# Idle transposes of the identity in the routing stage of a two-layer decoder step

**Profile.** One profiled execution on the slowest core, in us unless ns is written; L12 is line 12 of the kernel. 1 busy time (PEld: TensorE's weight loads), 2 busy tenths in 40 slices (PEclk: granted clock), 3 DMA queues, 4 the chain that ended last, 5 costly groups with the idle time before them and its releaser, 6 DMA issues. The chain is left out here.

```text
span 2381.7 us, 35809 instructions
## 1 busy us (share of the span) xinstructions
PE 2230.7 (94%) x12388; PEld 1971.5 (83%) x12389; DVE 1271.1 (53%) x2049; ACT 996.3 (42%) x1589; POOL 301.4 (13%) x222
## 2 busy tenths in 40 slices
PE   7999999699999997999999999998996999999991
PEld 7999988678888886879999999996786788888880
DVE  4434442556547655427545555453665545567455
ACT  5111122345547654212443444445453445566442
POOL 0000000001111101113222222113000000110003
PEclk9999999799999998999999999999997999999995
DMA  5011121447769975542333334426524575788676
GB/s 188 27 54 54 45 105 45 177 185 293 289 228 378 379 264 143 202 129 96 125 86 113 120 111 127 126 77 228 202 79 172 200 271 200 290 302 305 252 229 251
DMA packets 212379, 425.57 MB, mean 179 GB/s; under 512 B 34864, under 2 KB 87856, under 8 KB 208944
## 3 DMA queue, kind: packets, MB, share of 16 engines
q1 hardware_dynamic: 191360, 349.90, 42.1%
q0 software_dynamic: 12416, 45.09, 5.5%
q10 hardware_dynamic: 8496, 29.13, 3.0%
HBM read 349.10 MB, written 85.48 MB: 182 GB/s over the span
## 5 line engine op out<-in xcount | busy, mean ns | idle before, releaser
L1115 DVE TENSOR_TENSOR raw_low_w<-raw_w,raw_high_w 128x2048 fp32r<-128x2048 f32 x128 | 287.2, 2285 | 24.3 <-ACT raw_high_w L1020 24.2
L1723 PE MATMUL hd_pj<-lb_xh,lr_wh 128*128 128x384 f32 (+1 forms) x768 | 270.7, 352 | 3.5 <-PEq L1381 3.5
L1723 PE MATMUL hd_pj<-lb_xh,lr_wl 128*128 128x384 f32 (+1 forms) x768 | 252.6, 329 | 0.0
L1723 PE MATMUL hd_pj<-lb_xl,lr_wh 128*128 128x384 f32 (+1 forms) x768 | 252.5, 329 | 0.0
L1020 ACT ACTIVATE raw_high_w<-raw_w 128x2048 fp32r<-128x2048 f32 x120 | 223.1, 1911 | 25.7 <-DMA raw_w<-in_expert_w 25.7
L1115 DVE TENSOR_TENSOR e_wl_w<-raw_w,e_wh_w 128x2048 fp32r<-128x2048 f32 x62 | 139.3, 2288 | 157.6 <-ACT e_wh_w L1020 157.6
L229 PE MATMUL cv_pp<-lx_xh,lx_wh 128*128 128x384 f32 (+1 forms) x576 | 189.4, 329 | 3.0 <-DVE lx_wl L420 3.0
L229 PE MATMUL cv_pp<-lx_xh,lx_wl 128*128 128x384 f32 (+1 forms) x576 | 188.5, 327 | 0.0
L229 PE MATMUL cv_pp<-lx_xl,lx_wh 128*128 128x384 f32 (+1 forms) x576 | 188.5, 327 | 0.0
L943 PE MATMUL e_pa<-raw_high_w,e_xh 128*128 128x512 f32 x424 | 167.1, 394 | 12.1 <-DVE e_xl L1125 8.4
L943 PE MATMUL e_pb<-raw_high_w,e_xh 128*128 128x512 f32 x424 | 170.3, 402 | 0.0
(11 more groups left out here) (290 smaller groups left out, 4671.3 us busy)
## 6 DMA issues: line engine op xcount, KB each, us to landing
raw_w<-in_expert_w SPq DMA_DIRECT2D x96, 2048.0 KB, 11.8
s_ys<-e_ys ACTq DMA_DIRECT2D x50, 512.0 KB, 6.3
s_ys<-e_zero SPq DMA_DIRECT2D x32, 512.0 KB
lr_wr<-in_w_heads SPq DMA_DIRECT2D x32, 512.0 KB, 5.5
mg_og<-s_og SPq DMA_DIRECT2D x24, 520.0 KB, 4.5
h<-in_conv_w_in_t SPq DMA_DIRECT2D x7, 1536.0 KB, 6.5
s_og<-hd_ob SPq DMA_DIRECT2D x16, 520.0 KB, 6.0
hd_vb<-out_o_v SPq DMA_DIRECT2D x16, 512.0 KB, 7.1
```

Of the source, the lines that this page charges most:

```text
L1115: op = dve.tensor_tensor(wl[m][:, k, :], raw[m][:, k, :], wh[m][:, k, :].bitcast(F32), ALU.subtract)
L1723: mm = pe.matmul(pj[x % 2][:, 0:cn], w[:, q % 2, k, :], v[:, k, c0:c0 + cn], start=(k == 0 and m == 0), stop=(k == DK - 1 and m == 2))
```

**Starting point.**

| what | before |
|---|---|
| time, median of 3 runs | 2383.04 us (2382.55 to 2384.77) |
| profiled execution's own time | 2383.66 us |
| its span | 2381.7 us |
| TensorE (PE) busy | 2230.7 us (94%) |
| VectorE (DVE) busy | 1271.1 us (53%) |
| mean granted clock of TensorE | 0.966 |
| granted clock from 434 to 436 / 437 to 438 / 439 to 440 us | 1.00 / 0.50 / 0.50 |
| TensorE's last work before the routing stage of layer 0 ends at | 438.60 us |
| the same of layer 1 | 1812.05 us |

**Reference program.**

```python
flat_e = expert.reshape(-1)
counts = jax.ops.segment_sum(jnp.ones_like(flat_e), flat_e, num_segments=n_exp)
padded = (counts + EXPERT_BLOCK - 1) // EXPERT_BLOCK * EXPERT_BLOCK
pad_end = jnp.cumsum(padded)
pad_start = pad_end - padded
slot = pad_start[se] + jnp.arange(n_assign, dtype=jnp.int32) - start[se]
slot_tok = jnp.full((n_slots,), n_tok, jnp.int32).at[slot].set(stok)
...
ys = lax.map(expert_block, (xs, block_expert)).reshape(n_slots, d)
```

**Modification.** TensorE gets 50 transposes of the identity ahead of its wait for `both`, and 45 more between the counting products and the wait for `hr`. They write a PSUM bank (`pl[2]`) that the slot table's first product overwrites later; nothing reads what they leave there. Both stand in each layer's routing stage.

```diff
         @block.tensor
         def _(pe):
             flat = both.rearrange("p e t -> p (e t)")
+            idle_transposes(pe, G, pl[2][:, 0:P], 50)
             pe.wait_ge(both_ok, 1)
             pe.matmul(pl[1][:, 0:T * NE], G.ones[:, :], flat, start=True, stop=True).then_inc(count_ok, 1)
             pe.matmul(pl[0][:, 0:T * NE], G.upper[:, :], flat, start=True, stop=True).then_inc(count_ok, 1)
+            idle_transposes(pe, G, pl[2][:, 0:P], 45)
             for n in range(2 * T):
```

**Outcome.** Run time stayed within half a per cent, up by 0.16%.

The changed kernel took 2387.0 us (median of 20 runs, 2380.5 to 2392.2), against 2383.03 us for the kernel before in the same sessions (20 runs, 2378.1 to 2387.4). The ratio is 1.0016, with a 95% interval from 1.0009 to 1.0023: 2.1 to 5.5 us slower. Single runs of one kernel spread over some 10 us, and the traced run of the changed kernel, at 2390.19 us, lies 3.2 us above its median, so that the span of one trace can't carry a difference of 4 us; the steps inside the traces have to.

The account below looks back on a forecast made before the run. The routing was taken as bound by VectorE's chain: 1.5 us lost on the first count, the 0.89 us table wait gone, net about 0.6 us lost per layer, 1.2 us in both; likeliest 2384.3 us, range 2381.5 to 2388.5.

Parts of the forecast that it names:

- the 1.2 us of the sum: Routing stages of both layers: a net loss of about 0.6 us in each layer, 1.2 us in both.
- behind it nothing changes: After the routing: no change, since the experts' first transposes wait for the gather, not for the clock.
- The overrun of the first group: Routing, 50 transposes ahead of the counts: 7.8 to 8.4 us, ending near 447.5, first count 1.5 us late.
- The wait of 0.89 us for the table: Routing: VectorE's 0.89 us wait for the slot table goes, as the 18 products end with their last input.
- The 0.20 us for a slow transpose: Routing: one transpose takes 6.85/34 = 0.20 us at the lower clock; 23 to 30 of the 50 are slow.
- VectorE's chain bounds the routing: Routing stage: bound by VectorE's chain of small operations, with TensorE's idle time there off the path.
- The strongest slower case: Routing: clock doesn't rise, table some 7 us late per layer, 2397 us; slower by over 0.2% had chance 0.12.

**Why the prediction was right in its bounds and wrong in its reason.**

The forecast was 2384.3 us, no difference beyond 0.2%, with a range from 2381.5 to 2388.5. The measured 2387.0 us lies in it, 4 us above the kernel before instead of the 1.2 us of the sum. That it lies there is luck so far as the reason goes: the sum's 1.2 us were to come from VectorE's chain in the routing, and the loss that the traces show comes from elsewhere. Its size is also less sure than the first runs make it look, for 12 more runs of the changed kernel gave a ratio of 1.0009 (0.9997 to 1.0020). Step by step:

**The main cause of the loss that the traces show lies in the stage of the heads, layer 1's attention, which the forecast ruled out ("behind it nothing changes").** The code of 95 more transposes, not their work, moves TensorE's later loads of instructions. One that fell 21.8 us after the start of the heads now falls 4.9 us after it, among reads of small rows there. Four of these took 4.26 us to issue instead of 2.68, the third block of the projections' weights was ready 30.15 us after the stage's start instead of 26.26, TensorE waited 3.7 us for it, and its granted clock was at 0.50 from 1087 to 1093 us. The stage took 564.8 us in one trace of the changed kernel and 561.6 in the other, and 556.6 to 557.7 in the six traces of the kernel before and of variants with other numbers or forms of the transposes. With the same transposes run from short loops the load stood at 20.5 us, the heads took 556.6 us, and the ratio to before was 0.9999 (0.9990 to 1.0008), against 1.0016 (1.0009 to 1.0023) and 1.0009 (0.9997 to 1.0020) with them written out. With 33 transposes more than in the change the load came back to 21.7 us and the heads to 557.7 us; the whole took 2387.13 us, a ratio of 1.0004 (0.9995 to 1.0013), for the 33 themselves made the step from layer 0's routing to its experts 1.7 to 1.9 us longer than with the change. So the cause is shown for the heads. How much of the whole 4 us it makes is not: both traces of the changed kernel are of runs above their medians (2390.19 us beside 2387.0, 2391.40 beside 2385.21), and 7.5 and 4.3 us are what those two lost in the heads. That it is TensorE's code is inferred: only its instructions differ, and the load moved with their number (21.8 us with none, 15.5 with 45 or 50, 12.2 with 71, about 5 with 95). That such a load holds up the issuing shows in all traces together: of 384 issues of such reads (into `hd_vb`) ten took 1.24 to 2.33 us, each with a 16.4 KB load (1.13 MB in 69) beside it, and none of the 359 without one took more than 1.10. How it does so is not settled by these runs.

**The overrun of the first group was sized right for the case that was forecast, which came in two of four routings.** It was put at 7.8 to 8.4 us for the 50 and 1.5 us of delay for the first count: in layer 0 they took 8.29 us, and VectorE's scan started 1.3 us later after the stage's start. The wait of 0.89 us for the table went, as forecast. VectorE's chain came out 0.48 us longer (forecast 0.6). In layer 1 the clock rose sooner, the 50 took 6.94 us, nothing was late, and the chain was 0.8 us shorter. In a second trace of the changed kernel it was the other way round: 7.40 us and a chain 0.4 us shorter in layer 0, 8.56 us and a chain 1.2 us longer in layer 1. Where the rise falls against the stage's start differs from layer to layer and run to run, so that over these four routings the chain is 0.1 us longer in the mean, not 0.6. The 0.20 us for a slow transpose was read from a group into which the rise falls; with 26 put in instead of the 50, they took 5.62 us in layer 1, where the clock rose 0.3 us ahead of their end: 0.22 us each.

**That VectorE's chain bounds the routing, so that its delay comes through to the experts, was wrong.** The routing ends when the last tile's rows have been stored, behind three weight loads of 2 MB. The experts started 1.39 to 1.42 us after that landing in 15 of the 16 routings traced, whether VectorE's chain had ended 2.6 us ahead of it or 0.3 us behind it. With only the 45 transposes in, VectorE's chain ended 0.8 us earlier than before in both layers, and the experts started 0.7 and 2.0 us later. So neither the overrun nor the gain could show at its size; only with the 50 alone, where the chain ended at 21.03 us, might a part of it have come through.

**The strongest slower case didn't come.** It had the clock stay low through both groups; in both layers of both traces of the changed kernel the clock rose during the 50, and the 45 took 5.08 us (0.11 us each).

**What stays open.** The store at the routing's end landed between 19.6 and 21.6 us after its start, earliest in layer 1 of the kernel before. The changed kernel's two routings together, up to the experts' first products, were 1.3 and 1.9 us longer than in the one trace of before. Loads of code that fell among the weight loads were the first suspect, but the run with the transposes in loops had none of the 16.4 KB loads there, and the store landed at 20.7 and 20.9 us. With only the 45 the routings were 2.6 us longer and the ratio 1.0009 (0.9999 to 1.0019), with the heads no longer than before. Whether the transposes delay that store or the spread is the DMA's own, these runs don't tell.

**What to carry to other kernels.**

Work put into an engine's idle time is not free of consequences because it ends in time: written out, it is code, and here it moved later loads of instructions; where such a load lands among transfers that another stage is about to wait for, that stage can pay, here 600 us away. In this kernel the filler brought no gain that was measured in any form; from a short loop it cost nothing that was measured (0.9999). After a change of code length look at where the queue of instruction loads has packets. And before summing delays of an engine's chain, look at what the barrier behind it waits for: here it was a store queued behind weight loads, not the chain.

**What the runs showed of the hardware.**

- One instruction load of 16.4 KB among reads of small rows at the start of the heads went with 3.94 to 4.26 us instead of 2.68 to 2.86 us for issuing four of them, in both traces of the changed kernel; where it fell 12 us or more after the stage's start, issuing took 2.68 to 2.86 us. In all eight traces an issue of a read into `hd_vb`, as those four, never took more than 1.10 us without such a load beside it (359 issues), and up to 2.33 us with one (25).
- The same 50 transposes took 8.29 us in layer 0 and 6.94 us in layer 1 of one execution, and 7.40 and 8.56 us in another, by where in them the granted clock rose.
- A wait of TensorE of 2.4 to 2.5 us was followed by a lower clock in one trace (0.61 from 1091 to 1095 us, the changed kernel's second) and by none in that with 33 more transposes; the heads took 561.6 and 557.7 us.
- Waits of 1.6 to 2.0 us at the same place, in three more traces, were not followed by a lower clock either.
